# Attention units in another order on three engines: row minima ahead of the weights, three units in flight, and w_mod products that alternate between two PSUM banks

## The chip, the cores and the metric

One core of one Trainium2 chip runs the kernel. The metric is the device time of one execution in microseconds, the median of three runs.

## What is computed

A two-layer backbone over 256 context tokens and 256 latent tokens, with 1024 features, in fp32. The part that matters here:

```python
for l in range(DEPTH):                                   # DEPTH = 2
    mod   = split(cond     @ w_mod[l] + b_mod[l], 6)     # 1024 -> 6144, one row
    mod_c = split(cond_ctx @ w_mod[l] + b_mod[l], 6)
    ...                                                  # norm, modulate, input projection
    # 4 heads of differential attention, head size 2 x 64, values 128 wide:
    o = sdpa(q[0], k[0], v) - lam * sdpa(q[1], k[1], v)
    # 4 heads of latent attention, q and k 64 + 32 wide, values 64 wide:
    o = sdpa(q, k, v)
    ...                                                  # recurrence, output projection, FFN or experts
def sdpa(q, k, v, scale):
    return softmax(scale * q @ k.T) @ v
```

Context queries read the 256 context keys, latent queries read all 512. In layer 1 context queries aren't needed. Shift and scale of a layer's first norm are the first four of the twelve 512-column chunks of `w_mod[l]`; the gates and the second norm's values are chunks 4 to 11.

## The kernel before, in words

Every engine runs its own instruction stream, and semaphores tie them together. The program goes through stages (input projection with the recurrence, attention preparation, attention, output projection, feed-forward or experts), and `phase_end` (L420) makes TensorE, ScalarE and VectorE meet at each stage's end. All big weights come through one ring of three 1 MB buffers, `raw`, in a fixed list of slabs; SyncE issues two DMAs of 512 KB for a slab (L585) when the slab three places earlier was used. Slabs of `w_mod` are multiplied straight from `raw`; all others are first split into a high and a low part.

The attention stage works through a list of units (`units`, one query tile of 128 tokens and one head). Layer 0 has 32: 8 differential units with context queries (256 keys), 8 differential with latent queries (512 keys), 8 latent-attention ("MLA") units with 256 keys and 8 with 512. Layer 1 has 16: 8 differential and 8 MLA units, all with 512 keys. What is done for a unit u:

- TensorE `scores` (L1022 differential, two matmuls; L1025 MLA, one) into `tmp` bank pair u % 2. It waits for the exponentials of unit u - 2, which free the bank.
- VectorE `maximum`: a row maximum of each bank (L1961), then a small op that makes the bias of the exponential, minus maximum times scale (L1963).
- ScalarE: one exponential for each bank (L1442), with row sums, into `probs` buffer u % 2; it waits until the transposes of unit u - 2 have read that buffer.
- VectorE `weights`: reciprocals of the sums (L1976); for a differential unit also a product with lambda (L1978), a scaling of the second probabilities (L1979) and the combination with the first (L1980).
- TensorE `probs_transposes` (L767) into `acc[0]`, ScalarE's copy to `probsT` (L1452), TensorE `values` (L1047) into `acc[2]`, VectorE `finish` (a copy, L1951, or for MLA a product with the reciprocal, L1949).

The order of each engine's stream is written out by hand in loops over u. In iteration u, TensorE does scores(u), values(u - 2), probs_transposes(u - 1), then one piece of `w_mod` work. VectorE does weights(u - 1), maximum(u), an addition to `mod_cols` in some iterations (L1736), finish(u - 2). ScalarE does exp(u), the probsT copy of u - 1, and in every second iteration `mod_row_copy` (L1301).

`MOD_BESIDE` lists the `w_mod` slabs that are multiplied beside attention, one for each iteration: in layer 0 32 slabs (chunks 4 to 11 of layer 0, 0 to 7 of layer 1), so one for each unit; in layer 1 8 slabs (chunks 8 to 11), so one beside each differential unit. A chunk has two slabs, kh = 0 in an even iteration and kh = 1 in the next. All products (`mod_product`, L779) accumulate in `acc[1]`. ScalarE then copies the bank to `mod_row`, TensorE sums and turns it with four small matmuls (`mod_columns`, L790) into `acc[3]`, and VectorE adds the bias. The product with kh = 0 waits until the row of the chunk before has been copied out of `acc[1]`:

```python
if kh == 0 and mod_before(l, n):
    pe.wait_ge(*sig("mod_row").at(mod_before(l, n)))
```

Beside this, ScalarE squares the differential outputs after the last differential unit (L1462), and takes a root (L1465), for which it loads another function table and then the one of the exponential again; VectorE sums the squares and normalises (L1995 to L2007).

## Time and profile before

| | us |
|---|---|
| median of three runs | 2074.03 (2063.4 to 2076.7) |
| the profiled execution's own time | 2072.85 |
| its span, first to last instruction | 2070.9 |
| attention stage of layer 0 | 269.9 to 430.5 |
| attention stage of layer 1 | 1082.2 to 1160.8 |

The profiled execution's own time is the span and 1.95 us around it. Its mean granted TensorE clock is 0.953 of full speed. In the rows below, a timeline row gives start, duration, engine, line, operation, tiles (output<-inputs), shape and the number of merged instructions; a bracket is the idle time of the engine ahead of it and who ended that. Matmuls overlap, so the time that one group takes on TensorE is best read as the difference between the starts of two groups that follow each other without a bracket. An fp32 matmul stands as two or more records. A row of windows gives the stretch, its length, then busy time and instructions of TensorE's matmuls, its weight loads, VectorE, ScalarE and GpSimd, then TensorE's granted clock, the DMA engines' busy share and GB/s.

### The profile page before, as it was taken

To read this page: it belongs to the slowest core of one execution; us is meant where nothing else is said; L and a number is where in the kernel's file an instruction comes from. 1 tells how busy PE (TensorE), PEld (TensorE's weight loads), DVE (VectorE), ACT (ScalarE), POOL (GpSimd) and SP (SyncE) were. 2 spreads that over 40 slices of the span, in tenths; PEclk is the share of its full clock that TensorE was granted. 3 is DMA by queue.
4 is the path that set the end of the run, shared out by engine and by line. 5 is a ranking of instruction groups with operands and counts; after the bars stand their busy time and mean duration, and the time that the engine had idled before them with its cause. 6 is when DMAs were issued, how large, how long until landed. Compare 5 with 4: busy or idle time off the path is not lost.

```text
span 2070.9 us, 27506 instructions
## 1 busy us (share of the span) xinstructions
PE 1904.7 (92%) x9302; PEld 1515.6 (73%) x9302; DVE 1273.4 (61%) x1825; ACT 1058.2 (51%) x1487; POOL 97.1 (5%) x148
## 2 busy tenths in 40 slices
PE   5999977887999999978987868999999999999996
PEld 3888744476888888867764766878787878888885
DVE  2645455444233423354366448898989898989896
ACT  3533333334232122253334327787877777778784
POOL 0253000000000000004300000000000000000000
PEclk9999978999999999998999768999999999999998
DMA  8312045751123313313214019999999999999994
GB/s 295 124 47 75 21 143 177 253 161 61 62 82 120 104 61 109 95 37 118 75 30 154 21 60 289 355 336 356 337 353 340 353 339 354 341 351 346 338 359 173
DMA packets 292059, 404.00 MB, mean 195 GB/s; under 512 B 13584, under 2 KB 225680, under 8 KB 291984
## 3 DMA queue, kind: packets, MB, share of 16 engines
q1 hardware_dynamic: 291984, 402.99, 58.3%
q8 instruction: 49, 0.80, 0.2%
q14 instruction: 26, 0.21, 0.0%
HBM read 401.89 MB, written 1.05 MB: 195 GB/s over the span
## 4 chain that ended last, share of the span: by engine, by line
PE 50%; DVE 3%; ACT 2%; issue 1%; POOL 0%; DVEq 0%; ACTq 0%; PEldq 0%
PE acc L687 35%; PE acc L930 4%; PE tmp L669 2%; PE acc L833 1%; PE tmp L681 1%; PE acc L656 1%; PE tmp L656 1%; PE acc L756 1%; PE acc L1047 1%; PE tmp L881 1%; PE acc L632 1%; DVE small L1961 0%; PE tmp L767 0%; ACT w_hi L394 0%; ACT probs L1442 0%
## 5 line engine op out<-in xcount | busy, mean ns | idle before, releaser
L1611 DVE TENSOR_TENSOR w_lo<-raw,w_hi 128x1024 fp32r<-128x1024 f32 x528 | 626.1, 1222 | 82.5 <-ACT w_hi L1218 77.4
L1218 ACT ACTIVATE w_hi<-raw 128x1024 fp32r<-128x1024 f32 x528 | 544.1, 1058 | 120.7 <-PE acc L687 66.9
L687 PE MATMUL acc<-w_hi,hg_hi 128*128 128x512 f32 x704 | 282.5, 401 | 6.2 <-DVE w_lo L1611 6.2
L687 PE MATMUL acc<-w_hi,hg_lo 128*128 128x512 f32 x704 | 275.9, 392 | 0.0
L687 PE MATMUL acc<-w_lo,hg_hi 128*128 128x512 f32 x704 | 275.1, 391 | 0.0
L397 DVE TENSOR_TENSOR w_lo<-raw,w_hi 128x2048 fp32r<-128x2048 f32 (+2 forms) x68 | 152.8, 2263 | 168.8 <-ACT w_hi L394 168.5
L394 ACT ACTIVATE w_hi<-raw 128x2048 fp32r<-128x2048 f32 (+2 forms) x68 | 125.6, 1870 | 148.5 <-PE acc L756 123.6
L756 PE MATMUL acc<-w_hi,hT_hi 128*128 128x512 f32 x448 | 176.7, 394 | 8.7 <-PEq L422 5.3
L756 PE MATMUL acc<-w_hi,hT_lo 128*128 128x512 f32 x448 | 175.3, 391 | 0.0
L756 PE MATMUL acc<-w_lo,hT_hi 128*128 128x512 f32 x448 | 175.3, 391 | 0.0
L687 PEld LDWEIGHTS acc<-w_hi,hg_hi 128*128 128x128 f32 x704 | 132.8, 189 | 32.1 <-issue 6.4
L687 PEld LDWEIGHTS acc<-w_hi,hg_lo 128*128 128x128 f32 x704 | 132.6, 188 | 28.4
L687 PEld LDWEIGHTS acc<-w_lo,hg_hi 128*128 128x128 f32 x704 | 133.1, 189 | 25.3
L687 PE MATMUL acc<-w_hi,eT_hi 128*128 128x512 f32 x352 | 139.0, 395 | 0.0
L687 PE MATMUL acc<-w_hi,eT_lo 128*128 128x512 f32 x352 | 137.4, 390 | 0.0
L687 PE MATMUL acc<-w_lo,eT_hi 128*128 128x512 f32 x352 | 137.1, 390 | 0.0
L930 PE MATMUL acc<-w_hi,hT_hi 128*128 128x512 f32 (+3 forms) x304 | 121.0, 398 | 4.5 <-DVE w_lo L397 4.5
L930 PE MATMUL acc<-w_lo,hT_hi 128*128 128x512 f32 (+3 forms) x304 | 116.1, 382 | 0.0
L930 PE MATMUL acc<-w_hi,hT_lo 128*128 128x512 f32 (+3 forms) x304 | 116.1, 382 | 0.0
L779 PE MATMUL acc<-raw,cond_act 128*32 128x512 f32 x384 | 62.7, 734 | 54.8 <-ACT mod_row L1301 38.2
L1442 ACT ACTIVATE probs<-tmp,stats 128x512 f32<-128x512 f32 (+1 forms) x72 | 43.9, 613 | 129.4 <-DVE stats L1963 129.4
L756 PEld LDWEIGHTS acc<-w_hi,hT_hi 128*128 128x128 f32 x448 | 84.8, 189 | 27.0 <-PEq L422 5.5
(289 smaller groups left out, 2946.0 us busy)
## 6 DMA issues: line engine op xcount, KB each, us to landing
raw<-moe_w_gate SPq DMA_DIRECT2D x176, 512.0 KB, 5.6
raw<-moe_w_up SPq DMA_DIRECT2D x176, 512.0 KB, 6.1
raw<-moe_w_down SPq DMA_DIRECT2D x176, 512.0 KB, 5.1
raw<-w_mod SPq DMA_DIRECT2D x96, 512.0 KB, 4.7
raw<-w_in SPq DMA_DIRECT2D x44, 512.0 KB, 4.7
raw<-ffn_w_gate SPq DMA_DIRECT2D x22, 512.0 KB, 4.0
raw<-ffn_w_up SPq DMA_DIRECT2D x22, 512.0 KB, 5.0
raw<-ffn_w_down SPq DMA_DIRECT2D x20, 512.0 KB, 4.8
```

What stands on the lines that cost most here:

```text
L394: nc.scalar.activation(hi, src, ACT.Copy).then_inc(*hi_split.did(i))
L397: nc.vector.tensor_tensor(lo, src, hi.bitcast(F32), ALU.subtract).then_inc(*lo_split.did(i))
L632: mm = nc.tensor.matmul(acc[0][:, t * EXPERTS:(t + 1) * EXPERTS], part[:, k, (2 + t) * P:(3 + t) * P].bitcast(F32), router[:, k, :], start ...
L656: mm = nc.tensor.matmul(gather_banks[r][:, o:o + P], part[:, t, k * P:(k + 1) * P], pick_tok[:, t, :], start=(t == 0), stop=(t == 1))
L669: nc.tensor.matmul(scatter_banks[r][:, :], pick_slot[:, t, :], y_sb[:, n * 512:(n + 1) * 512], start=True, stop=True)\
L687: mm = nc.tensor.matmul(bank[:, :], st[:, k0 + kk, :], e_moving(wt, q, kk, n0), start=(first and kk == 0 and wt is w_hi and st is st_hi), ...
L756: mm = nc.tensor.matmul(acc[t][:, 0:bb - a], st[:, k, t * P:(t + 1) * P], wt[:, kk, a:bb], start=(s == 0 and kk == 0 and st is stat_hi and ...
L779: mm = nc.tensor.matmul(bank[32 * kk:32 * kk + 32, :], cond_act[:, 4 * kh + kk, :], view(raw, i, 4, 512)[:, kk, :], start=(kh == 0), stop= ...
L930: mm = nc.tensor.matmul(acc[t][:, 0:bb - a], st[:, 4 * kh + kk, t * P:(t + 1) * P], wt[:, kk, a:bb], start=(kh == 0 and kk == 0 and st is ...
L1218: nc.scalar.activation(e_half(w_hi, q, half), e_half(raw, q, half), ACT.Copy).then_inc(*sig("e_hi").did((q, half)))
L1442: ins = nc.scalar.activation(probs[:, u % 2, g, 0:keys], tmp[2 * (u % 2) + g][:, 0:keys], ACT.Exp, bias=stats[:, 32 + o:33 + o], scale=sc, ...
L1611: tt(e_half(w_lo, q, half), e_half(raw, q, half), e_half(w_hi, q, half).bitcast(F32), ALU.subtract).then_inc(*sig("e_lo").did((q, half)))
```

## The change

Four things. First, TensorE's iteration u is now scores(u), probs_transposes(u - 2), values(u - 3); ScalarE's is exp(u), probsT copy of u - 2; VectorE's is the `mod_cols` addition, minimum(u), weights(u - 1), finish(u - 3). Second, the queries are stored times minus scale, so that VectorE's row minimum is the bias itself, and the small op of L1963 goes; a differential unit's probabilities are combined by one op, p0 + p1 * factor, where before there were two, and the reciprocal of the first sum is applied in `finish`. Third, the `w_mod` products of a chunk c go to `acc[1]` or `acc[3]` by the parity of c, `mod_columns` goes into the first columns of the same bank, and a product with kh = 0 waits for the bias addition of chunk c - 2 in place of the row copy of c - 1. Fourth, layer 0 has 24 slabs beside attention and layer 1 has 16.

```diff
-MOD_BESIDE = [... + [(1, n, kh) for n in range(8) for kh in range(2)],
-              [(1, n, kh) for n in range(8, MOD_CHUNKS) for kh in range(2)]]
+MOD_BESIDE = [... + [(1, n, kh) for n in range(4) for kh in range(2)],
+              [(1, n, kh) for n in range(4, MOD_CHUNKS) for kh in range(2)]]
...
+        unit_stats = place("unit_stats", [P, 4, 8])
...
+        def beside_bank(c):
+            return acc[1 + 2 * (c % 2)]
...
-            def mod_product(l, n, kh, bank):
+            def mod_product(l, n, kh, bank, free):
-                if kh == 0 and mod_before(l, n):
-                    pe.wait_ge(*sig("mod_row").at(mod_before(l, n)))
+                if kh == 0 and free:
+                    pe.wait_ge(*free)
...
-                for u in range(len(us) + 2):
+                for u in range(len(us) + 3):
                     if u < len(us):
                         scores(u)
-                    if u >= 2:
-                        values(u - 2)
-                    if 1 <= u <= len(us):
-                        probs_transposes(u - 1)
+                    if 2 <= u < len(us) + 2:
+                        probs_transposes(u - 2)
+                    if u >= 3:
+                        values(u - 3)
                     if mods_beside(l, u):
                         ml, mn, kh = mods_beside(l, u)
-                        if kh and u > 1:
-                            mod_columns(*mod_before(ml, mn), acc[3])
-                        mod_product(ml, mn, kh, acc[1])
+                        c = u // 2
+                        if kh and c:
+                            mod_columns(*mods_beside(l, u - 2)[0:2], beside_bank(c - 1))
+                        mod_product(ml, mn, kh, beside_bank(c), sig("mod_cols").at(mods_beside(l, u - 4)[0:2]) if c >= 2 else None)
...
-                for u in range(len(us) + 1):
+                for u in range(len(us) + 2):
...
-                        act.wait_ge(*sig("neg_max").at((l, u)))
+                        act.wait_ge(*sig("least").at((l, u)))
...
-                                                       bias=stats[:, 32 + o:33 + o], scale=sc, accum_out=stats[:, 34 + o:35 + o])
+                                                       bias=unit_stats[:, u % 4, g:g + 1], scale=-1.0, accum_out=unit_stats[:, u % 4, 2 + g:3 + g])
...
-                    if u:
-                        kind, t, h = us[u - 1]
+                    if u >= 2:
+                        kind, t, h = us[u - 2]
...
+                def minimum(u):
                     dve.wait_ge(*sig("scores").at((l, u)))
-                    for g in range(ng):
-                        ins = nc.vector.tensor_reduce(small[:, 16 + o + g:17 + o + g], tmp[2 * (u % 2) + g][:, 0:keys], AX.X, ALU.max)
-                    linked(ins)
-                    ts(stats[:, 32 + o:32 + o + ng], small[:, 16 + o:16 + o + ng], -sc, None, ALU.mult).then_inc(*sig("neg_max").did((l, u)))
+                    for g in range(2 if kind == "da" else 1):
+                        ins = nc.vector.tensor_reduce(unit_stats[:, u % 4, g:g + 1], tmp[2 * (u % 2) + g][:, 0:keys], AX.X, ALU.min)
+                    ins.then_inc(*sig("least").did((l, u)))
...
-                        linked(tt(stats[:, s + 2:s + 3], stats[:, s + 1:s + 2], lam[:, l, 4:5], ALU.mult))
-                        linked(ts(probs[:, u % 2, 1, 0:keys], probs[:, u % 2, 1, 0:keys], stats[:, s + 2:s + 3], None, ALU.mult))
-                        stt(probs[:, u % 2, 0, 0:keys], probs[:, u % 2, 0, 0:keys], stats[:, s:s + 1], probs[:, u % 2, 1, 0:keys], ALU.mult, ALU.add).then_inc(*sig("probs").did((l, u)))
+                        linked(stt(st[:, 6:7], st[:, 5:6], st[:, 2:3], lam[:, l, 4:5], ALU.mult, ALU.mult))
+                        stt(probs[:, u % 2, 0, 0:keys], probs[:, u % 2, 1, 0:keys], st[:, 6:7], probs[:, u % 2, 0, 0:keys], ALU.mult, ALU.add).then_inc(*sig("probs").did((l, u)))
...
-                for u in range(len(us) + 2):
+                for u in range(len(us) + 3):
+                    if u >= 4 and u % 2 == 0 and u <= len(MOD_BESIDE[l]) + 1:
+                        mod_cols_add(*MOD_BESIDE[l][u - 4][0:2], beside_bank(u // 2 - 2))
+                    if u < len(us):
+                        minimum(u)
                     if 1 <= u <= len(us):
                         weights(u - 1)
-                    if u < len(us):
-                        maximum(u)
-                    if mods_beside(l, u) and u > 2 and mods_beside(l, u)[2] == 0:
-                        mod_cols_add(*MOD_BESIDE[l][u - 4][0:2], acc[3])
-                    if u >= 2:
-                        finish(u - 2)
+                    if u >= 3:
+                        finish(u - 3)
```

The squares, the root and the normalisation come one to two iterations later. The products at the start of the kernel (the head's four chunks) get the same waits as before, now passed in as arguments.

## Rows read from the trace of the kernel before

**Rows 1.** The page: busy time and share of the span by engine.

```profile
PE 1904.7 (92%) x9302; PEld 1515.6 (73%) x9302; DVE 1273.4 (61%) x1825; ACT 1058.2 (51%) x1487; POOL 97.1 (5%) x148
```

**Rows 2.** Windows, layer 0's attention: context differential, latent differential, context MLA, rest.

```profile
269.90:310.30 40.40, 31.87 (x158) 15.93 (x158) 18.31 (x64) 12.83 (x43) 0.00 (x0) 0.68 0.57 183
310.30:358.60 48.30, 37.52 (x218) 19.72 (x214) 24.57 (x65) 16.90 (x44) 0.00 (x0) 0.85 0.54 172
358.60:388.00 29.40, 22.77 (x174) 14.47 (x170) 12.82 (x47) 14.06 (x36) 0.00 (x0) 1.00 0.83 268
388.00:430.50 42.50, 34.31 (x230) 21.09 (x226) 14.97 (x48) 12.95 (x30) 0.00 (x0) 0.96 0.73 238
```

**Rows 3.** Windows, layer 1's attention: differential units, then MLA units and the end.

```profile
1082.20:1126.30 44.10, 31.86 (x196) 16.07 (x196) 24.49 (x64) 17.74 (x43) 0.00 (x0) 0.92 0.52 167
1126.30:1160.80 34.50, 30.36 (x144) 22.85 (x140) 15.96 (x45) 15.37 (x31) 0.00 (x0) 0.71 0.10 31
```

**Rows 4.** Waits of TensorE, layer 0's attention stage: us in total, times, longest.

```profile
PE acc L779 <- ACT mod_row L1301: 29.4, 15, 3.0
```

**Rows 5.** Timeline, layer 1, two latent differential units.

```profile
1098.85 1.13 PE L1022 MATMUL tmp<-dakT,daqT 64*128 64x512 f32 x4
...
1099.90 1.16 PE L1047 MATMUL acc<-pj,probsT 128*128 128x128 f32 x8
1100.02 1.29 DVE L1961 TENSOR_REDUCE small<-tmp 128x1 f32<-128x512 f32 x2 [1.50 <-PE tmp L1022]
1100.90 0.60 PE L767 MATMUL acc<-const,probs 128*128 128x128 f32 x4
1101.34 0.95 PE L790 MATMUL acc<-const,mod_row 128*128 128x2 f32 x8
...
1101.55 0.69 ACT L1442 ACTIVATE probs<-tmp,stats 128x512 f32<-128x512 f32 x1 [3.75 <-DVE stats L1963]
...
1102.22 1.07 PE L779 MATMUL acc<-raw,cond_act 128*32 128x512 f32 x8
...
1103.03 0.17 DVE L1976 RECIPROCAL stats<-stats 128x2 f32<-128x2 f32 x1 [1.32 <-ACT probs L1442]
1103.21 1.13 PE L1022 MATMUL tmp<-dakT,daqT 64*128 64x512 f32 x4
...
1104.62 1.28 DVE L1961 TENSOR_REDUCE small<-tmp 128x1 f32<-128x512 f32 x2
...
1106.14 0.69 ACT L1442 ACTIVATE probs<-tmp,stats 128x512 f32<-128x512 f32 x1 [2.65 <-DVE stats L1963]
...
1107.95 0.60 ACT L1301 ACTIVATE mod_row<-acc 128x512 f32<-128x512 f32 x1
...
1108.61 1.06 PE L779 MATMUL acc<-raw,cond_act 128*32 128x512 f32 x8 [2.74 <-ACT mod_row L1301]
```

**Rows 6.** Timeline, TensorE: a context differential unit in layer 0.

```profile
299.92 0.70 PE L1022 MATMUL tmp<-dakT,daqT 64*128 64x256 f32 x4
300.56 0.71 PE L1047 MATMUL acc<-pj,probsT 128*128 128x128 f32 x4
```

**Rows 7.** Timeline, TensorE: a context MLA unit in layer 0, with mod_columns.

```profile
370.64 0.70 PE L1025 MATMUL tmp<-mkT,mqT 96*128 96x256 f32 x2
...
373.67 0.70 PE L1025 MATMUL tmp<-mkT,mqT 96*128 96x256 f32 x2
```

**Rows 8.** Timeline, TensorE: a 512-key MLA unit in layer 1, without w_mod work.

```profile
1130.75 0.60 PE L767 MATMUL acc<-const,probs 128*128 128x128 f32 x4
...
1132.98 0.61 PE L767 MATMUL acc<-const,probs 128*128 128x128 f32 x4
```

**Rows 9.** Windows: the densest stretch of w_mod loads.

```profile
375.00:385.00 10.00, 6.34 (x48) 3.47 (x48) 3.13 (x15) 6.28 (x14) 0.00 (x0) 1.00 0.95 316
```

**Rows 10.** Timeline, TensorE at the low clock, layer 0.

```profile
276.04 1.94 PE L779 MATMUL acc<-raw,cond_act 128*32 128x512 f32 x8
```

**Rows 11.** Timeline, ScalarE's table loads in layer 1's MLA units.

```profile
1138.28 1.28 ACT L1442 ACT_TABLE_LOAD   x1
```

## Prediction of the time after

> **What bounds the kernel now.** I began with the page. TensorE is busy for 92% of the span and no other engine comes near [rows 1], so time can only be gained where TensorE stands idle or at the low clock. The page's 40 slices show those places as digits below 9 for TensorE and its clock: in the first quarter, and again about the middle; the second half is the expert loop, full throughout, which the change leaves alone. So I cut the two attention stages, the only place that the diff touches in substance, into windows by kind of unit [rows 2, 3]. Layer 0's stage takes 160.6 us with TensorE busy for 126.5 and a mean clock of 0.86; layer 1's takes 78.6 with 62.2 and 0.83. As the clock has two levels, 2.4 and 1.2 GHz, a mean of 0.86 is 28% of the stage, 45 us, at the low one, and 0.83 is 27 us. Neither VectorE (18.3 of 40.4 us, 24.6 of 48.3) nor ScalarE (12.8, 16.9) nor the DMA (share 0.54 to 0.83) is full. The stages wait on a round trip. The waits say which: of layer 0's 34 us of idle TensorE, 29.4 in 15 waits are products that wait for ScalarE's mod_row copy [rows 4].
>
> The timeline of two units shows the trip [rows 5]. Scores end at 100.0 (counting from 1000 us), maximum 100.02, exponentials 101.55, weights from 103.03, and only behind these the next unit's maximum at 104.62, though its scores, begun at 103.21, take about 1.1 us; exponentials 106.14, then the row copy at 107.95, then the product at 108.61, after 2.74 us of idle. From the scores at 98.85 to the next ones behind the product (1.0) is 10.76 us for two units, 5.4 each.
>
> **The change part by part, at full clock.** TensorE's work comes from the differences of starts [rows 5]: scores 1.05 (98.85 to 99.90), values 1.00, four transposes 0.44, mod_columns 0.88, product 0.99, say 1.0. A 512-key differential unit is thus 1.05 + 1.00 + 0.44 + 1.0 = 3.49, with columns 4.37; the mean of the two is 3.93. A 256-key differential unit: scores 0.64 and values 0.44 [rows 6] (299.92 to 300.56, and values somewhat under half of 1.00); with 0.22, 1.0 and half of 0.88 it is 2.74. A 256-key MLA unit with columns is 3.03 (370.64 to 373.67), so its mean is 2.59 [rows 7]. A 512-key MLA unit without w_mod work is 2.23 (130.75 to 132.98) [rows 8], with it 3.67.
>
> *The order.* New order: the row copy's wait is gone, because product c needs the columns of c - 2, which VectorE adds at the head of iteration 2c, behind a mod_columns two products back. What is late next? In iteration u + 1, transposes(u - 1) needs ScalarE's copy of u - 2, which stands behind exp(u), that behind minimum(u), that behind scores(u). From the start of scores(u) that is 1.17 (98.85 to 100.02), minimum 1.34 (1.29 and a hand-over), exponentials and copy 1.81 (106.14 to 107.95) and some 0.2 of hand-overs: 4.5 us. By TensorE's own work these transposes start at 3.49 + 1.05 = 4.54. That is a tie on units without columns, and 0.9 us of slack on the others. So the round trip is just covered; I charge 0.1 us a unit. Queued behind a late transpose are values, product and the next scores, since TensorE's stream is in order. VectorE per unit: minima 1.29, weights 1.59 before (103.03 to 104.62), 1.1 with one full-width op of two gone, and a finish of some 0.3: 2.7 of 3.93. ScalarE 1.81 and half a row copy, 0.3: 2.1. Both fit. weights(u - 1), now behind minimum(u), is needed only in iteration u + 1.
>
> *The small ops.* Removed: the bias op, 0.24 with its hand-over (100.02 + 1.29 to 101.55), and some 0.5 of the weights for each differential unit. Both sat in the round trip before; now VectorE has room, so by themselves they give nothing beyond the tie above.
>
> *The DMA.* A slab is 1.049 MB. The densest stretch moved 316 GB/s at share 0.95 [rows 9], 332 at full share, 3.15 us a slab. Layer 0's 8 short differential units now ask for one in 2.74 us: 0.41 us each, 5 of them behind the three slabs already there, 2 us. In the long ones (3.93) the ring fills again, and its lead of two slabs carries most of the 8 short MLA units (2.59). Layer 1 (3.93 and 3.67) is covered. Before, w_out's slabs came behind 8 slabs, now behind 16: they are issued from the product of unit 13 on, and have over 10 us left. Nothing.
>
> The Trainium skill ("DMA: Bandwidth & Descriptors", section "Where 436 GB/s comes from") puts HBM's limit for a core at about 358 GB/s; that would be 2.93 us a slab, and the sum 1 us shorter. No row of these stages shows more than 316.
>
> *Layer 0.* Work: 8 x (2.74 + 3.93 + 2.59 + 2.23) = 91.9. Waits: start with the first table load and exponentials, 2 (one unit's trip, less what scores and products of two more units cover); ties 3; DMA 2; the root's two table loads (1.28 each, [rows 11]) 1.5; the last 8 units, where trip and work tie again and VectorE normalises, 2; the three draining iterations and the last columns, 3.5 (2 to 6). That is 105.9. The same slots for before give 103.4 of work, 34.1 idle and, for 45 us at the low clock, some 20 more: 157.5 of 160.6, so 3 are missing from such a sum: 108.9. *Layer 1.* 8 x (3.93 + 3.67) = 60.8, start 2, ties 1, tables 1, drain 3.5, missing 1: 69.3. The moved slabs cost 8 x 1.44 = 11.5 here and save the same in layer 0.
>
> *The clock.* A product took 1.94 us at the low level [rows 10] against 1.06 [rows 5]; it costs half its own time. Layer 0's last 42 us ran at 0.96 and its context MLA units at 1.00, both with a wait in every second unit still in them (22.8 busy of 29.4), its first units at 0.68, its long ones at 0.85 [rows 2]. After the change the waits are shorter everywhere and TensorE is busy for over 85% by the sums above. I take some 10% low: 5 us in layer 0, 3 in layer 1. It lies between 0 and the shares of before, 28% and 34%, which would be 12 us more in each layer.
>
> The Trainium skill ("TensorE: Matmul & The Clock Gate", "Part 1: The HAM clock gate") says that the default is throttled and activity lifts it; by it alone both stages would run at full clock and the sum would be 8 us shorter. The rows agree in direction.
>
> *Sum.* Layer 0: 108.9 + 5 = 114, 46.6 saved. Layer 1: 69.3 + 3 = 72.3, 6.3 saved. Head and other stages: 0 (the same waits; 1 us either way from another clock state at the next stage's start). 2072.85 - 53 = 2020; as ties may be half as dear, 2018. The median of the runs is 1.2 us above the profiled execution, below what can be told.
>
> **Rivals.** *A, the clock stays low for the same share.* For it: from 270 to 359 us it was low for a good fifth of the time with TensorE busy for 31.9 of 40.4 and 37.5 of 48.3 us, a share no smaller than in the stretch that ran at 1.00. Against it: that stretch itself, with shorter waits. Price: 12 + 11 us more than forecast: 2041. The same page of the Trainium skill ("A second HAM failure mode: psum-queue depth-cycling") tells of short idles between groups that cycle through PSUM banks and keep the clock switching; the products now do cycle, but the context MLA stretch kept 1.00 with longer idles than the new order leaves.
>
> *B, the DMA bounds.* If a slab takes the 3.91 us of the context MLA stretch's 268 GB/s [rows 2], the short differential units pay 5 x 0.76 = 4, the short MLA units 8 x 1.32 = 10.6, layer 1's MLA units 2: 2018 + 16 = 2034. Against it: that stretch was not full, share 0.83.
>
> *C, the units don't overlap (slower).* exp(u) waits for transposes(u - 2), these for weights(u - 2), and each stands behind an earlier step in an in-order stream. If every unit had to finish its trip before the next, it would take 4.5 + transposes 0.44 + values 1.0 + w_mod work 1.44 = 7.4 for a long differential one. Without the w_mod work that is 5.96; half of it for 256 keys and 0.7 for an MLA unit with its single bank (both estimates) give 4.4, 3.6, and for 512-key MLA units 4.2 without and 5.6 with w_mod work. Layer 0 then takes 8 x (7.4 + 4.4 + 3.6 + 4.2) = 157 and 10 for start, tables, drain and what is missing, layer 1 8 x (7.4 + 5.6) = 104 and 7.5: 6 and 33 over before, 2112. It decides from a mean of some 5.0 us a unit on ((160.6 + 78.6) / 48). Against it: the two buffers of tmp and probs, and no step of unit u waits for one of the same iteration that stands behind it.
>
> *D, it does nothing:* the round trip only moves to another wait, and idle stays 34 us: 2068.
>
> **How the numbers follow.** Forecast 0.62, A 0.18, B 0.13, C 0.03, D 0.04. The time is the forecast's, 2018. Low end: no low clock (-8), no ties (-4), drain 2 instead of 3.5 in each layer (-3), start covered (-3): 2000. High end: A, 2041, which takes in B. Beyond it lie C and D and less than 1 in 10 on the low side. This kernel's measurement tells about 1% (21 us) from no change: faster by over 1% holds the forecast, B and nearly all of A, 0.93; within 1% D and little else, 0.04; slower C, 0.03.
>
> **What would show it.** Right: the stages end after some 114 and 72 us; products with kh = 0 stand back to back behind the transposes; TensorE's waits on mod_row near zero; the minimum starts as soon as scores end; clock above 0.93; in the short units waits of up to 0.5 us on the slabs. Wrong: scores waiting for exponentials, transposes waiting for combined probabilities, the DMA share near 1 through layer 0, a clock of 0.85, or a drain over 6 us.

## The result, and the profile after

The changed kernel takes 1998.85 us (median of 4 runs, 1996.17 to 2008.49) against 2072.2 us for the one before (4 runs, 2063.4 to 2076.7): ratio 0.964, 95% interval 0.960 to 0.967, 73 us less where 55 were forecast, and just under the forecast's low end of 2000. The direction and the place are as forecast; the size is not. The profiled execution took 1996.17 us, span 1994.2, mean granted clock 0.970.

The page, the line of busy times:

```profile
PE 1868.8 (94%) x9302; PEld 1493.1 (75%) x9302; DVE 1256.5 (63%) x1753; ACT 1060.7 (53%) x1487; POOL 97.1 (5%) x148
```

The count of matmuls has not moved [rows 1]: the same work, with TensorE's busy time 36 us shorter because less of it ran at the low clock, and the span 77 us shorter. The windows of the two stages after, cut by kind of unit as [rows 2] and [rows 3] were (layer 0's four, then layer 1's two):

```profile
267.70:290.30 22.60, 21.56 (x152) 10.30 (x152) 13.01 (x45) 12.54 (x42) 0.00 (x0) 0.92 0.83 286
290.30:320.80 30.50, 29.77 (x212) 16.34 (x208) 20.86 (x52) 16.87 (x44) 0.00 (x0) 1.00 0.88 303
320.80:344.00 23.20, 23.20 (x181) 15.24 (x177) 10.52 (x35) 12.26 (x34) 0.00 (x0) 1.00 0.93 324
344.00:371.00 27.00, 22.06 (x140) 15.67 (x136) 14.96 (x38) 13.16 (x30) 0.00 (x0) 0.99 0.23 76
1020.77:1049.71 28.94, 26.97 (x185) 13.57 (x185) 19.32 (x45) 17.02 (x42) 0.00 (x0) 1.00 0.76 245
1049.71:1085.86 36.15, 35.23 (x253) 23.28 (x249) 15.31 (x43) 17.68 (x37) 0.00 (x0) 1.00 0.82 270
```

Layer 0's stage is now 103.2 us (from 160.6), its long units 30.5 us for eight (from 48.3), and layer 1's is 65.1 us (from 78.7) although it carries eight more products. The clock stands at 1.00 in four of the six rows. Of the 76.7 us between the two profiled executions, the stages are 57.4 + 13.6 = 71.0; the other 5.7 lie elsewhere. Whether they are the change's is open. What is left of the span without the two stages was 1831.6 us before and 1825.9 after, and another profile of either kernel repeated that, 1832.3 and 1827.0. But b_banks and b_24_16, which differ from the kernel before only inside the two stages, have 1825.2 and 1827.6, so an amount of this size also comes without the new order. One place where the two kernels differ there is TensorE's clock: from 30 to 60 us behind the end of layer 1's attention the granted clock is 0.81 before and 0.88 after. The waits of TensorE in layer 0's stage:

```profile
PE acc L771 <- ACT probsT L1455: 4.8, 6, 1.3
...
PE acc L782 <- DMA raw<-w_mod: 0.7, 1, 0.7
```

The 29.4 us that products waited for mod_row [rows 4] are gone, and the waits inside the stage are 6.0 us together (the two kinds shown, and one of 0.5 on VectorE). The timeline of two long units shows why (TensorE, VectorE and ScalarE; the stage's layer is 0, but the shapes are those of [rows 5]):

```profile
305.08 1.13 PE L1025 MATMUL tmp<-dakT,daqT 64*128 64x512 f32 x4
...
306.14 0.66 PE L771 MATMUL acc<-const,probs 128*128 128x128 f32 x4
306.26 1.29 DVE L1957 TENSOR_REDUCE unit_stats<-tmp 128x1 f32<-128x512 f32 x2 [1.90 <-PE tmp L1025]
...
306.64 1.06 PE L1050 MATMUL acc<-pj,probsT 128*128 128x128 f32 x8
...
307.58 0.69 ACT L1445 ACTIVATE probs<-tmp,unit_stats 128x512 f32<-128x512 f32 x1 [2.79 <-DVE unit_stats L1957]
...
308.62 1.13 PE L1025 MATMUL tmp<-dakT,daqT 64*128 64x512 f32 x4
...
308.92 0.59 ACT L1455 ACTIVATE probsT<-acc 128x512 f32<-128x512 f32 x1
309.40 0.60 ACT L1306 ACTIVATE mod_row<-acc 128x512 f32<-128x512 f32 x1
...
309.68 0.66 PE L771 MATMUL acc<-const,probs 128*128 128x128 f32 x4
...
312.94 0.70 PE L1025 MATMUL tmp<-dakT,daqT 64*128 64x512 f32 x2
```

The reader is to see three things. TensorE has no bracket at all, in these rows or in those left out between them; the brackets stand at VectorE and ScalarE, which now wait for it. The row copy (309.40) is there as before, and nobody on TensorE waits for it. And from scores to scores it is 3.54 us (305.08 to 308.62) and 4.32 (to 312.94), where the forecast added up 3.49 and 4.37 of TensorE's own work: the units run at their work's pace. The tie is where the forecast put it: from the scores at 305.08 to the end of the copy at 309.51 is 4.43 us, and the next transposes start 0.17 later, at 309.68.

### The profile page after: what moved, and what is told of

Its sections match the earlier page's. It is cut to its first block, busy times and chain, and to the rows that moved or that the text cites. A ratio compares the mean times of both kernels' runs of the same rounds, so it can differ in the third digit from the quotient of the medians.

```text
span 1994.2 us, 27438 instructions
## 1 busy us (share of the span) xinstructions
PE 1868.8 (94%) x9302; PEld 1493.1 (75%) x9302; DVE 1256.5 (63%) x1753; ACT 1060.7 (53%) x1487; POOL 97.1 (5%) x148
## 4 chain that ended last, share of the span: by engine, by line
PE 52%; DVE 3%; ACT 2%; issue 1%; DMA 0%; POOL 0%; DVEq 0%; ACTq 0%; PEldq 0%
PE acc L691 36%; PE acc L933 4%; PE tmp L673 1%; PE acc L836 1%; PE tmp L685 1%; PE acc L660 1%; PE tmp L660 1%; PE acc L760 1%; PE acc L1050 1%; PE acc L782 1%; PE tmp L884 1%; PE acc L636 0%; PE tmp L1028 0%; PE acc L771 0%; ACT w_hi L395 0%
## 5 line engine op out<-in xcount | busy, mean ns | idle before, releaser
L395 ACT ACTIVATE w_hi<-raw 128x2048 fp32r<-128x2048 f32 (+2 forms) x68 | 125.5, 1869 | 147.0 <-PE acc L760 123.5
L691 PEld LDWEIGHTS acc<-w_hi,hg_hi 128*128 128x128 f32 x704 | 132.9, 189 | 33.2 <-issue 6.4
L760 PEld LDWEIGHTS acc<-w_hi,hT_lo 128*128 128x128 f32 x448 | 84.4, 188 | 17.7
L760 PEld LDWEIGHTS acc<-w_lo,hT_hi 128*128 128x128 f32 x448 | 84.5, 189 | 17.1
```

Of the source, the lines that this page charges most:

```text
L395: nc.scalar.activation(hi, src, ACT.Copy).then_inc(*hi_split.did(i))
L691: mm = nc.tensor.matmul(bank[:, :], st[:, k0 + kk, :], e_moving(wt, q, kk, n0), start=(first and kk == 0 and wt is w_hi and st is st_hi), ...
L760: mm = nc.tensor.matmul(acc[t][:, 0:bb - a], st[:, k, t * P:(t + 1) * P], wt[:, kk, a:bb], start=(s == 0 and kk == 0 and st is stat_hi and ...
```

## The experiments

The stages are compared by their lengths, from the first scores to the first transpose of the next stage, and by how long TensorE was idle in them (length less busy time), as the clock and the waits can then be told apart. Ratios are against the kernel before, run on the same chip, which took 2068.7 to 2072.2 us in the four sets of runs. Lengths, idle and low time are of the one profiled execution, the median is of all. "Low" is the time at 1.2 GHz, twice one minus the mean granted clock times the length.

| kernel | median us | ratio (95%) | layer 0: length, idle, low | layer 1: length, idle, low |
|---|---|---|---|---|
| before | 2072.2 | 1 | 160.6, 34.1, 45 | 78.7, 16.4, 27 |
| before_again | 2073.1 (one run) | | 160.2, 33.2, 45 | 78.6, 16.4, 27 |
| after | 1998.9 | 0.964 (0.960-0.967) | 103.2, 6.6, 4 | 65.1, 2.9, 0 |
| after_again | 2001.6 | 0.968 (0.966-0.971) | 103.8, 7.1, 4 | 65.1, 2.9, 0 |
| b_banks | 2016.9 | 0.975 (0.973-0.978) | 122.3, 7.4, 15 | 68.2, 11.6, 12 |
| a_one_bank | 2050.9 | 0.991 (0.988-0.994) | 127.8, 26.2, 13 | 82.0, 16.2, 7 |
| b_24_16 | 2066.0 | 0.999 (0.997-1.000) | 147.0, 30.3, 47 | 88.6, 18.1, 18 |
| a_two_units | 2042.4 | 0.986 (0.982-0.989) | 134.1, 21.2, 35 | 81.6, 13.6, 11 |
| a_weights_first | 2015.1 | 0.973 (0.969-0.976) | 109.8, 9.9, 11 | 72.9, 6.7, 10 |
| a_old_ops | 2003.3 | 0.968 (0.964-0.972) | 105.1, 8.2, 4 | 67.5, 2.9, 5 |
| a_32_8 | 2000.3 | 0.967 (0.964-0.969) | 111.8, 3.7, 4 | 60.9, 3.7, 17 |
| a_28_12 | 2003.3 | 0.968 (0.966-0.970) | 107.2, 6.4, 0 | 61.8, 5.3, 0 |
| a_28_12_early | 1999.0 | 0.965 (0.963-0.968) | 106.5, 4.3, 4 | 63.6, 4.7, 8 |
| a_half_loads | 1995.3 | 0.963 (0.959-0.967) | 102.4, 5.9, 4 | 66.4, 1.9, 5 |

(The number of products in a stage differs: 32 and 8 in before, b_banks and a_32_8, 28 and 12 in the two of that name, 24 and 16 in the others. One is worth 1.44 us with its share of the columns.)

### The two banks alone, and everything but them

b_banks is the kernel before with the products on alternating banks; VectorE's addition moves to the head of the iteration, since the products now wait for it.

```diff
-                        mod_product(ml, mn, kh, acc[1])
+                        mod_product(ml, mn, kh, beside_bank(c), sig("mod_cols").at(mods_beside(l, u - 4)[0:2]) if c >= 2 else None)
```

> The kernel before with the two product banks alone (its order of units, its 32 and 8 slabs). Theory 1 (round trip): the row copy's wait goes, but each long differential unit still needs maximum, exponentials and weights one behind the other, since weights(u - 1) stands ahead of maximum(u): 1.6 + 1.5 + 1.6 = 4.6 us a unit where the changed kernel has 3.9 and the kernel before 5.4. Layer 0's stage 118 to 128 us, layer 1's 70 to 76, time 2025 to 2040. Rival (the banks are all of it): layer 0's stage under 112, time under 2010. Rival (the order is all of it): stages 155 and 77, time over 2060.

a_one_bank is the changed kernel with one bank for the products and one for the columns, and with the wait for the row copy back:

```diff
-                        mod_product(ml, mn, kh, beside_bank(c), sig("mod_cols").at(mods_beside(l, u - 4)[0:2]) if c >= 2 else None)
+                        mod_product(ml, mn, kh, acc[1], sig("mod_row").at(mods_beside(l, u - 2)[0:2]) if c else None)
```

> The changed kernel with all products back in one bank, columns in another, and the product with kh = 0 waiting for the row copy of the chunk before. Theory 1: the copy stands behind scores, minimum, exponentials and the probabilities' copy of the same iteration, 4.9 us after the start of scores, where the product could go at 2.5: 2.4 us lost for each pair of long units, 1 to 1.5 for short ones, 12 chunks in layer 0 and 8 in layer 1: layer 0's stage 125 to 135 us, layer 1's 78 to 85, and the clock falls again in them (below 0.93); time 2035 to 2050. Rival (the order is all of it): stages below 110 and 68, time below 2005.

The banks alone bring 52 us of the change's 69 to 73 (2068.7 before on that chip, 2016.9). That is more than was expected of them: the time is 8 us below the expected range and layer 1's stage 2 us. The expectation had 4.6 us for each long unit in the old order. Layer 0's idle time falls from 34.1 to 7.4 us, almost as low as after the whole change (6.6). Scores to scores, two of the long units take 4.37 and 3.58 us, their work's pace; the three behind them take 4.92, 3.80 and 5.38 (the next scores start at 333.82), with short waits of the values for ScalarE's copy in two of them:

```profile
311.77 1.13 PE L1024 MATMUL tmp<-dakT,daqT 64*128 64x512 f32 x4
...
316.14 1.13 PE L1024 MATMUL tmp<-dakT,daqT 64*128 64x512 f32 x4
...
319.72 1.13 PE L1024 MATMUL tmp<-dakT,daqT 64*128 64x512 f32 x4
321.05 1.16 PE L1049 MATMUL acc<-pj,probsT 128*128 128x128 f32 x8 [0.20 <-ACT probsT L1455]
...
324.64 1.13 PE L1024 MATMUL tmp<-dakT,daqT 64*128 64x512 f32 x4
...
328.44 1.13 PE L1024 MATMUL tmp<-dakT,daqT 64*128 64x512 f32 x4
330.23 1.16 PE L1049 MATMUL acc<-pj,probsT 128*128 128x128 f32 x8 [0.66 <-ACT probsT L1455]
```

That is 4.41 us a unit over these five, all at full clock, against 3.81 (30.5 for eight) after the change. So the old order costs something even with two banks, though less than expected.

Layer 1 is another matter: its idle time falls only from 16.4 to 11.6 us. What is left in b_banks are waits of the round trip itself, and it takes the new order (with eight products more) to bring them to 2.9:

```profile
PE acc L1049 <- ACT probsT L1455: 6.2, 7, 1.7
PE acc L770 <- DVE probs L1983: 4.1, 1, 4.1
```

The other way round, the new order with one bank keeps the old wait. TensorE's waits of a_one_bank, layer 0's stage and then layer 1's:

```profile
PE acc L782 <- ACT mod_row L1305: 20.3, 11, 2.8
...
PE acc L782 <- ACT mod_row L1305: 13.9, 7, 3.1
```

By the medians it is 18 us faster than before, and the change is 15 to 18 us faster than the banks alone, so the two parts add up to the whole, 52 + 18 = 70, as far as these runs can tell. They can't tell it closely: the five executions of a_one_bank took 2039, 2041, 2051, 2051 and 2055 us, and the profile is of the first of them. The stages and the time are as expected (the median 1 us above 2035 to 2050), but the clock of 0.95 and 0.96 isn't: it was expected below 0.93. The wait for mod_row is in ScalarE's stream: the copy stands behind two exponentials and the probsT copy of its iteration, and the new order keeps it there.

### The order: how many units are in flight, and what VectorE does first

a_two_units puts TensorE's values(u - 2) and transposes(u - 1) back, and what hangs on them, but leaves the minima ahead of the weights:

```diff
-                    if 2 <= u < len(us) + 2:
-                        probs_transposes(u - 2)
-                    if u >= 3:
-                        values(u - 3)
+                    if u >= 2:
+                        values(u - 2)
+                    if 1 <= u <= len(us):
+                        probs_transposes(u - 1)
```

> The changed kernel with two units in flight as before (values of u - 2, transposes of u - 1), minima still ahead of the weights, two banks. Theory 1: transposes(u - 1) now wait in iteration u for weights(u - 1) behind minimum(u) behind scores(u): 1.2 + 1.3 + 1.1 + 0.2 after the start of scores, then 0.44 and 1.44 of products and columns: 5.6 us for a long differential unit, 4.3 for a short one: layer 0's stage 135 to 150, layer 1's 75 to 82, time 2035 to 2055, so slower than the banks alone (2017). Rival (two units are enough): stages within 5 us of the changed kernel's 103 and 65.

2042.4 us: 41 to 43 more than the change and 25 more than the banks alone, in the expected range. TensorE's waits in its two stages:

```profile
PE acc L771 <- DVE probs L1973: 18.3, 15, 1.7
...
PE acc L771 <- DVE probs L1973: 12.5, 8, 3.5
```

Weights(u - 1) now stand behind minimum(u), which waits for scores(u), and the transposes of the same iteration need them. Three units in flight with the weights first, the next run, gain little on the banks alone: 2015.1 against 2016.9 us, with the two stages 8 us shorter together. So the third unit in flight is of little use by itself: it is the condition on which the minima can go ahead.

a_weights_first keeps three units in flight and puts weights(u - 1) ahead of minimum(u) on VectorE:

```diff
-                    if u < len(us):
-                        minimum(u)
                     if 1 <= u <= len(us):
                         weights(u - 1)
+                    if u < len(us):
+                        minimum(u)
```

> The changed kernel with weights(u - 1) again ahead of minimum(u) on VectorE. Theory 1: VectorE and ScalarE then go minimum, exponentials, weights, next minimum, 1.3 + 1.5 + 1.1 = 3.9 us for a long differential unit, a tie with TensorE's 3.9; the changed kernel is slowed by 0.1 to 0.4 us on each differential unit: stages 104 to 109 and 65 to 68, time 2000 to 2008. Rival (minima ahead is what the new order gains): as the kernel with banks alone, 2015 or more.

2015.1 us, 13 to 16 more than the change's two medians. The expected range, 2000 to 2008, missed it, as the expectation took the place of the minima for a matter of a tie; the rival's time (2015 or more) came true. By the medians the minima's place is nearly all that the new order gains on the banks alone; by the lengths of the stages it is 14 of 22 us. Where the time lies is a surprise: its windows for the first stretch of layer 0, its long units, and the first stretch of layer 1 are

```profile
269.30:296.40 27.10, 24.57 (x152) 12.14 (x152) 14.11 (x47) 12.56 (x42) 0.00 (x0) 0.81 0.74 247
296.40:327.80 31.40, 29.80 (x212) 16.34 (x208) 21.06 (x51) 16.45 (x44) 0.00 (x0) 1.00 0.85 279
...
1029.00:1065.70 36.70, 30.92 (x184) 15.91 (x184) 19.81 (x45) 16.71 (x42) 0.00 (x0) 0.86 0.61 192
```

The long units in the middle of layer 0 cost 0.9 us more than after the change; the first stretches of the two stages cost 4.5 and 7.8. Of these 12.3 us, 5.3 are more idle time of TensorE and 7.0 longer busy time, as the clock is lower there (0.81 and 0.86, against 0.92 and 1.00). The timeline of the start of layer 1's stage, with the weights first:

```profile
1034.42 0.17 DVE L1970 RECIPROCAL unit_stats<-unit_stats 128x2 f32<-128x2 f32 x1 [2.85 <-ACT probs L1445]
1034.44 1.13 PE L1025 MATMUL tmp<-dakT,daqT 64*128 64x512 f32 x4 [1.23 <-ACT probs L1445]
...
1035.55 1.28 DVE L1957 TENSOR_REDUCE unit_stats<-tmp 128x1 f32<-128x512 f32 x2
...
1036.86 0.69 ACT L1445 ACTIVATE probs<-tmp,unit_stats 128x512 f32<-128x512 f32 x1 [2.48 <-DVE unit_stats L1957]
...
1038.34 0.17 DVE L1970 RECIPROCAL unit_stats<-unit_stats 128x2 f32<-128x2 f32 x1 [1.51 <-ACT probs L1445]
1038.36 1.13 PE L1025 MATMUL tmp<-dakT,daqT 64*128 64x512 f32 x4 [1.03 <-ACT probs L1445]
...
1042.87 1.09 PE L771 MATMUL acc<-const,probs 128*128 128x128 f32 x4 [3.37 <-ACT probsT L1455]
```

and the same place after the change:

```profile
1026.16 0.17 DVE L1970 RECIPROCAL unit_stats<-unit_stats 128x2 f32<-128x2 f32 x1 [0.86 <-ACT probs L1445]
1026.18 1.13 PE L1025 MATMUL tmp<-dakT,daqT 64*128 64x512 f32 x4 [1.23 <-ACT probs L1445]
...
1026.68 0.69 ACT L1445 ACTIVATE probs<-tmp,unit_stats 128x512 f32<-128x512 f32 x1
...
1028.56 0.15 DVE L1970 RECIPROCAL unit_stats<-unit_stats 128x2 f32<-128x2 f32 x1
...
1030.76 0.63 PE L771 MATMUL acc<-const,probs 128*128 128x128 f32 x4 [0.63 <-ACT probsT L1455]
```

With the weights first, VectorE and ScalarE take turns: reciprocal, weights, minimum (VectorE, 2.4 us), then two exponentials (ScalarE, 1.5), and only then the next reciprocal. That ring is 3.92 us a unit (1034.42 to 1038.34), with ScalarE idle for 2.48 of it, and none of its steps is TensorE's. With the minima first the exponentials of unit u run while VectorE does the weights of u - 1, and the next reciprocal comes after 2.40 (1026.16 to 1028.56). In the middle of the stage TensorE needs some 3.9 us a unit anyway (the forecast's 3.93; 3.81 in the window after the change), so a ring of 3.92 is hidden. At the stage's start TensorE has neither transposes nor values to do, and the ring sets the pace: two more waits of 1.03 and 3.37, and behind the second the clock is low (the transposes at 1042.87 take 1.09 in place of 0.63).

a_old_ops brings back a small op behind the minimum and the second full-width op in the weights:

```diff
+                    ts(unit_stats[:, u % 4, 0:g + 1], small[:, 16 + 8 * (u % 2):17 + 8 * (u % 2) + g], 1.0, None, ALU.mult).then_inc(*sig("least").did((l, u)))
...
+                        linked(ts(probs[:, u % 2, 1, 0:keys], probs[:, u % 2, 1, 0:keys], st[:, 6:7], None, ALU.mult))
+                        stt(probs[:, u % 2, 0, 0:keys], probs[:, u % 2, 0, 0:keys], 1.0, probs[:, u % 2, 1, 0:keys], ALU.mult, ALU.add).then_inc(*sig("probs").did((l, u)))
```

> The changed kernel with the small ops back: an op between minimum and exponentials (0.2 us) and a second full-width op in weights (0.5 us). Theory 1: the first lies in the round trip that ties on every second unit: 0.1 to 0.2 us for each of 48 units, the second is hidden: stages 105 to 109 and 66 to 68, time 2002 to 2008. Rival (VectorE's room hides both): within 2 us of the changed kernel.

2003.3 us, 2 to 4 more than the change's two medians: within the expected range, and at the edge of what can be told. The stages are 1.8 and 2.4 us longer. In layer 0 that is 1.6 us more idle time, the expected cause; in layer 1 the idle time is the same 2.9 us, and the difference is 5 us at the low clock where the change has none.

### Where the slabs are multiplied

b_24_16 is the kernel before, and a_32_8 the changed one, with the other's list of slabs; a_28_12 lies between, and a_28_12_early also takes the last columns out of the drain, one iteration behind their product.

```diff
-... + [(1, n, kh) for n in range(4) for kh in range(2)],
-              [(1, n, kh) for n in range(4, MOD_CHUNKS) for kh in range(2)]]
+... + [(1, n, kh) for n in range(8) for kh in range(2)],
+              [(1, n, kh) for n in range(8, MOD_CHUNKS) for kh in range(2)]]
```

> The kernel before with 24 and 16 slabs beside attention in place of 32 and 8, nothing else. Theory 1: layer 0's last 8 units fall from 4.7 to 2.5 us (-17), layer 1's last 8 rise from some 2.9 with the low clock to 4.7 (+12): time 2060 to 2072. Rival (the distribution is what gains): below 2040.

> The changed kernel with the old 32 and 8 slabs. Theory 1: layer 0's last 8 units have idle TensorE now (22.1 busy of 27.0 us), so 8 products and 4 columns more, 11.5 us of work, cost it 6 to 8; layer 1's MLA units fall from 3.7 to some 2.7 with more waits and a lower clock, 6 to 9 less. Time within 4 us of the changed kernel, 1995 to 2003. Rival (the distribution is what gains): over 2015.

> The changed kernel with 28 and 12 slabs. Theory 1: layer 0 takes on 5.8 us of work and loses most of the 4.8 us of waits in its last units (as with 32 slabs, where 0.7 was left): stage 105 to 107; layer 1 sheds 5.8 us and gets some waits in four units without w_mod work: stage 60 to 62. Net -1 to -3 against the changed kernel. Rival (the waits of the last units aren't filled): no difference or slower.

> As a_28_12, with the last mod_columns of each layer issued one iteration after its product instead of behind all units. Theory 1: the end of each stage loses the columns and the addition behind them, 1.3 us each: 2 to 3 us less than a_28_12, so 3 to 6 below the changed kernel. Rival: another instruction was last there, and nothing changes.

Each lies within 5 us of its base, and the times of b_24_16 and a_32_8 are in their expected ranges. The gains expected of the other two, 1 to 3 and 3 to 6 us against the changed kernel, did not show. Before, 2066.0 us (10 runs) stands against 2068.7, with a ratio of 0.999 (0.997 to 1.000); after, 2000.3, 2003.3 and 1999.0 against 1998.9 and 2001.6. Eight products moved are 8.5 us more in one stage of the changed kernel and 4.2 less in the other for a_32_8, by the lengths; it would have been more in the second but for 17 us at the low clock there. The list is worth nothing that these runs can tell, in either kernel. With 32 slabs in layer 0 the loads do show, as two waits of 1.9 us together, at a share of 0.88 over the whole stage.

### The loads

a_half_loads loads half the columns of every slab that is multiplied beside attention, and so leaves half of those loads out; the products are as many and as wide, and read what stood in the buffer.

```diff
+                        if slabs[i][0][0] == "mod" and slabs[i][0][1:3] not in [(0, m) for m in MOD_HEAD]:
+                            cb, src = ca + (cb - ca) // 2, src[:, :, 0:(cb - ca) // 2]
```

> The changed kernel with only half of the columns of each w_mod slab beside attention loaded (so the output is wrong), all else the same. Theory 1: the loads cost one wait of 0.7 us and little more: layer 0's stage 101 to 103, time 0 to 3 us less. Rival B (the DMA bounds): layer 0's stage under 98, over 5 us less.

The window of layer 0's stage:

```profile
269.50:372.00 102.50, 96.53 (x672) 57.53 (x672) 59.35 (x170) 54.91 (x148) 0.00 (x0) 0.98 0.44 139
```

The share is 0.44 in place of 0.71, layer 0's stage is 0.8 us shorter, and layer 1's 1.3 us longer. The median, 1995.3 us (1991.3 to 2001.2), is 4 and 6 us below the changed kernel's two (0 to 3 were expected), whose executions scatter from 1996 to 2008. So what hangs on the loads is small and hardly told from nothing; rival B, which had layer 0's stage under 98 us without them, falls.

### The two kernels again

> The kernel before, a second profile, for the clock. If the low clock (0.86 and 0.83 of the two attention stages) is set by the kernel's own waits, both stages repeat within 0.03 and 3 us. If it is a matter of that one execution, one of them moves by more.

> The changed kernel once more, as the yardstick of this set: stages 103 and 65 us within 2, clock 0.97 to 1.00 in them, the rest of the span between 1825 and 1831 us as in the nine profiles so far, time 1996 to 2004.

Layer 0's stage of the kernel before, profiled anew and cut at the times of the first profile (by its own first and last instruction it is 160.2 us long):

```profile
269.90:430.50 160.60, 127.38 (x774) 72.09 (x773) 70.42 (x222) 57.05 (x153) 0.00 (x0) 0.86 0.65 210
```

0.86, as the first time, and 0.83 in layer 1; the changed kernel again has 0.98 and 1.00. For these two kernels the low stretches repeat and are no accident of one execution. It does not hold for every kernel. Of a_one_bank's five executions the two quick ones (2039 and 2041 us) had a mean granted clock of 0.966 and 0.965 over the whole span, the three others (2051 to 2055 us) 0.957 to 0.959. So one and the same kernel can spend more or less time at the low clock from one execution to the next.

## Where the prediction held, and which of its terms failed

**What was right.** The bound in layer 0 (TensorE idle behind one copy), the removal of that wait by the second bank, the times that make the tie on the transposes, the pace of the units, the clock's rise in both layers, and no cost from the moved slabs. In layer 1 the copy was only half of the story, which the prediction did not look up: the trace of before has 8.1 us of waits on it, of 16.4 us idle. Rivals C and D are gone with the stage lengths, B with a_half_loads, and A with the clock of 0.98 and 1.00.

**What was off.** The sum gave 2020 us for the profiled execution, which took 1996.2. Of the 24 us, 12 are waits that did not come, 6 the clock, and 6 the rest of the program. For the stages the forecast was 46.6 + 6.3 = 53 us; measured were 57.4 + 13.6 = 71. The forecast's own terms, against the windows:

| term, us saved | forecast, layer 0 + 1 | measured, layer 0 + 1 |
|---|---|---|
| idle TensorE | 20.1 + 8.9 | 27.5 + 13.5 |
| products moved | 11.5 - 11.5 | 11.5 - 11.5 |
| shorter busy time, mainly the clock | 15.0 + 8.9 | 18.4 + 11.6 |
| sum | 46.6 + 6.3 | 57.4 + 13.6 |

(Forecast idle saved is 34.1 less the waits of 14, and 16.4 less those of 7.5. Measured busy time is 126.5 to 96.6, and 62.3 to 62.2.)

**The step that failed first: the sum of the waits left.** It charged 14 us in layer 0 and 7.5 in layer 1; idle time was 6.6 and 2.9, so 12 us too much. Of its terms, the ties were charged at 3 and 1 us; in layer 0 two units pay 0.36 each, in layer 1 none. The DMA had 2 and shows one wait of 0.74. The start had 2 in each layer; layer 0's costs a few tenths, and only layer 1's is as charged (1.23 and 0.63). The drain was counted in part twice: the first three iterations of a stage lack transposes and values, the last three lack scores and products, and TensorE does each unit's work once; only the waits between them count. The drain of layer 0 has three waits (0.90, 0.47 and, at the stage's end, 0.34) where 3.5 were charged for waits and columns together, and the columns had been in the work already; layer 1's has 0.57 and 0.34 for the same charge. Only in layer 0's last eight units are the waits as long as forecast (the last of these rows is the drain's first):

```profile
347.88 0.41 PE L771 MATMUL acc<-const,probs 128*128 128x128 f32 x2 [1.26 <-ACT probsT L1455]
...
352.86 0.63 PE L771 MATMUL acc<-const,probs 128*128 128x128 f32 x4 [1.34 <-ACT probsT L1455]
...
358.22 0.63 PE L771 MATMUL acc<-const,probs 128*128 128x128 f32 x4 [0.54 <-ACT probsT L1455]
...
365.22 0.63 PE L771 MATMUL acc<-const,probs 128*128 128x128 f32 x4 [0.90 <-ACT probsT L1455]
```

Without the drain's they are 3.1 us, where 1.5 for the table loads and 2 for the tie and VectorE's normalisation had been put.

**The second: the clock.** "I take some 10% low", 8 us with its layer 1 part; the low stretch after the change is short, at the start of layer 0's stage, where the first product takes nearly twice its time and the next scores are slowed too (1.23 where [rows 6] have 0.70):

```profile
268.62 1.93 PE L782 MATMUL acc<-raw,cond_act 128*32 128x512 f32 x8
270.48 1.23 PE L1025 MATMUL tmp<-dakT,daqT 64*128 64x256 f32 x4
```

That stretch costs some 2 us (its low time of 4 at half speed); layer 1 has none. So 6 us of the miss is here. A single number for low clock, the same share for both layers, was put where the trace before offered only a range.

The 3 and 1 us that were called missing from such a sum came out at 2.7 and 1.4 (busy time of 96.6 less 91.9 of work and 2 for the clock, and 62.2 less 60.8), but the 3 was luck. It came from taking some 20 us as the cost of 45 us at the low clock in the kernel before; by the prediction's own rule, half, that is 22.5, and the sum for before would have missed only 0.6.

**The third: a term put at nothing.** "Head and other stages: 0", with 1 us either way for the clock at the next stage's start. The rest of the program took 5.7 us less in these profiles and 5.3 in the second pair, and moves over 7 us across all profiles. With it at 0 the time would have come to some 2001, inside the range; this term takes it below. Whether it was the change that moved it stays open.

**A mechanism that the prediction left out: the minima's place.** The prediction said of it that weights(u - 1) are needed only in iteration u + 1, and took the round trip as scores, minimum, exponentials, copy. It did not look at the other ring, weights and minimum on VectorE against exponentials on ScalarE, which with the weights first is 3.92 us by itself. In the forecast's sum it cost nothing, because the new order was summed and the old one was not; that did the total no harm, but a reader could not have told from it that swapping two steps of VectorE is worth some 15 us, most of it at the start of a stage.

**What stays open is when the clock falls.** Rival A did not come about, but why it did not is shown only in outline. a_one_bank had TensorE busy for 101.6 of 127.8 us, the same 79% as before, with waits of up to 2.8, and the clock was 0.95 there and 0.86 before (but that profile is of its quickest execution, and others had a lower clock); a_two_units, busy for 84% with shorter waits, had 0.87. The clearest fall is in a_32_8, layer 1's last units. Its one longer wait there (1.7 us, behind the two table loads) and the windows ahead of and behind it:

```profile
PE acc L771 <- ACT probsT L1455: 1.7, 1, 1.7
```

```profile
1063.00:1082.00 19.00, 17.24 (x106) 11.67 (x103) 10.53 (x28) 13.32 (x28) 0.00 (x0) 1.00 0.22 65
1082.00:1093.74 11.74, 10.85 (x53) 10.48 (x51) 4.30 (x11) 2.46 (x5) 0.00 (x0) 0.51 0.00 0
```

From 1.00 to 0.51, that is from 2.4 to 1.2 GHz, for the last 11.7 us of the stage; yet the two waits of over 1.2 us in the changed kernel's last units leave 0.99. What the table shows is this: the stages with most idle time (13 to 34 us) had 7 to 47 us at the low clock, those with least (2 to 7 us) had 0 to 17, and within either group the one does not follow the other (3.7 us idle and 17 low in a_32_8, 5.3 idle and none in a_28_12). How much a given wait brings is open, and so is whether the 30 us of shorter busy time would have come with half the waits left.

The Trainium skill ("TensorE: Matmul & The Clock Gate", "A second HAM failure mode: psum-queue depth-cycling") was weighed for rival A, since short idles between groups that cycle through banks are said there to keep the clock switching. The products now cycle, and the clock is 1.00 through layer 1 with 2.9 us idle; in b_banks, with the same cycling and 11.6 us idle, it is 0.91. So here the clock was full in spite of the cycling, where few idles were left.

## What to carry to other kernels

When one accumulator is drained by an engine that does other work first, try a second bank before a new order of the units: by itself it brought 52 of some 70 us here, with a few changed lines, and the new order by itself 18. Not tried was the cheapest rival, the row copy earlier in ScalarE's own stream. For a software pipeline over three engines, add up every ring that two engines form, not only the longest trip: a ring as long as the unit's own work is hidden in steady state and sets the pace in the fill, where the bound engine has less to do. And in a sum for such a stage, count each unit's work once and only waits in fill and drain; charge no iteration of the drain as idle.

## What the hardware showed that I had not expected

**The clock of a stage can repeat to two digits, and need not.** Two profiles of the kernel before, from different executions, have 0.86 and 0.83 in their two stages; two of the changed one, 0.98 and 1.00. But a_one_bank's executions fall into two groups, 10 to 16 us apart, with mean clocks of 0.965 and 0.958. Nor does the clock follow the busy share across kernels (84% busy with 0.87 in a_two_units, 79% with 0.95 in the profile of a_one_bank). One profile is not enough to price the clock.

**The loads move faster than the densest stretch of the stage before let one think.** That was 316 GB/s at a share of 0.95 [rows 9], 332 at full share. After the change, ten microseconds of layer 0's short units:

```profile
276.00:286.00 10.00, 9.37 (x75) 5.52 (x73) 6.37 (x24) 4.97 (x19) 0.00 (x0) 1.00 1.01 346
```

346 GB/s with the engines full: a slab takes 3.03 us, not 3.15, so each of these units fell 0.29 us behind and not 0.41. The Trainium skill ("DMA: Bandwidth & Descriptors", "Where 436 GB/s comes from") puts the limit of HBM for a core at about 358 GB/s; this stretch comes within 4% of it. The better figure stood in the trace of before, outside the stages that were read. The page's slices, 52 us each, show it in the expert loop:

```profile
GB/s 295 124 47 75 21 143 177 253 161 61 62 82 120 104 61 109 95 37 118 75 30 154 21 60 289 355 336 356 337 353 340 353 339 354 341 351 346 338 359 173
```

From 1300 to 2000 us the mean is 346 GB/s, and the fullest slice has 359, so the trace reaches that limit. The highest rate of a trace is best looked for over the whole span, not in the stage under study.
